# Attention probabilities divided by two engines: the second half of each head as a scaled copy on ScalarE

## What was changed

Half t = 0 is still divided by VectorE. Half t = 1 is multiplied by the reciprocal on ScalarE, as an activation of kind Copy whose scale is the column of `rden`. It stands in ScalarE's program after both exponentials of the next head and before the wait for the turn. Two semaphores are new: `den_inverted` from the reciprocal, on which VectorE (in place of its own step semaphore) and ScalarE wait, and `pn_second` from the scaled copy, on which TensorE waits beside `pn_done` before any of the four transposes.

```diff
@@ -952,6 +952,8 @@
                         ins.then_inc(S["e_done"], 1)
                 if i:
                     h = i - 1
+                    act.wait_ge(S["den_inverted"], h + 1)
+                    A(pr[h % 2][:, 1, :], pr[h % 2][:, 1, :], ACT.Copy, scale=rden[:, 1, h:h + 1]).then_inc(S["pn_second"], 1)
                     act.wait_ge(S["pt_done"], h + 1)
                     if h >= 4:
 
@@ -1597,10 +1599,9 @@
             def normalise(h):
 
                 dve.wait_ge(S["e_done"], 2 * h + 2)
-                link(dve.reciprocal(rden[:, :, h:h + 1], den[:, :, h:h + 1]))
-                for t in range(NT):
-                    ins = TS(pr[h % 2][:, t, :], pr[h % 2][:, t, :], rden[:, t, h:h + 1], None, ALU.mult)
-                ins.then_inc(S["pn_done"], 1)
+                dve.reciprocal(rden[:, :, h:h + 1], den[:, :, h:h + 1]).then_inc(S["den_inverted"], 1)
+                dve.wait_ge(S["den_inverted"], h + 1)
+                TS(pr[h % 2][:, 0, :], pr[h % 2][:, 0, :], rden[:, 0, h:h + 1], None, ALU.mult).then_inc(S["pn_done"], 1)
 
             for h in range(C_HEADS):
                 dve.wait_ge(S["s_done"], h // 2 + 1)
@@ -2239,6 +2240,7 @@
 
             def attn_turn(h):
                 pe.wait_ge(S["pn_done"], h + 1)
+                pe.wait_ge(S["pn_second"], h + 1)
                 if h >= 2:
                     pe.wait_ge(S["pt_copied"], h - 1)
                 for s_ in range(NT):
```

More of the change, by code:

```diff
@@ L318, in trunk @@
                 "w_done wdt_hi_done xg_hi_done xg_lo_done rstd_ready across_made across_copied ff_gate acc_rest y_clear acc_added v_evac gcur_done wdt_in wdt_lo_done win_evac win_in cmask_ready bias_made wr_in wr_ready "
-                "x_in gate_t0 t0_products x_ready xg_ready xs_copied xs_turned y_copied y_pe yhi ylo "
+                "x_in den_inverted pn_second gate_t0 t0_products x_ready xg_ready xs_copied xs_turned y_copied y_pe yhi ylo "
         ).split():
```

## The program it belongs to

```python
s = jnp.einsum('bhjqd,rbhjkd->bhjqrk', qb, kr).astype(jnp.float32) * scale
s = jnp.where(valid, s + bias.astype(jnp.float32)[None], -jnp.inf)
pr = jax.nn.softmax(s.reshape(Bsz, H, n_cb, NA_COL_BLOCK, kh * NA_KEY_COLS), axis=-1)
o = jnp.einsum('bhjqrk,rbhjkd->bhjqd', pr, vr)
```

## The kernel as it stood

| what | us |
|---|---|
| median of three runs | 1659.43 |
| lowest, highest run | 1659.09, 1993.88 |
| the profiled execution's own time | 1658.41 |
| its span in the profile | 1656.7 |
| TensorE, VectorE, ScalarE busy in the span | 1566.0, 1312.7, 1059.8 |
| mean granted clock of TensorE in the span | 0.97 |

### Its profile

How to read it: one execution, slowest core, us unless ns; L and a number is a source line. 1 busy time by engine, 2 the same in 40 slices (tenths; PEclk the granted TensorE clock), 3 DMA queues, 4 the chain that set the end, 5 groups by cost and what they waited for, 6 DMA issues and landing times.

```text
span 1656.7 us, 22177 instructions
## 1 busy us (share of the span) xinstructions
PE 1566.0 (95%) x8107; PEld 1329.9 (80%) x8107; DVE 1312.7 (79%) x1230; ACT 1059.8 (64%) x1003; POOL 70.1 (4%) x99
## 2 busy tenths in 40 slices
PE   6998889999898688999999999999999999999996
PEld 6987779999696367888888888888888888878875
DVE  4698665665755659889889889889889889889885
ACT  5555354434744557777777777777777777767774
POOL 3062010000000000000000000000000000000000
PEclk9998699999998889999999999999999999999999
DMA  9440267554545027999999999999999989999960
GB/s 302 149 132 28 78 169 250 178 202 158 200 156 177 2 83 261 377 377 354 378 356 321 373 383 356 374 332 346 379 375 358 377 329 354 377 338 341 384 258 26
DMA packets 201691, 445.27 MB, mean 269 GB/s; under 512 B 7182, under 2 KB 29946, under 8 KB 201642
## 3 DMA queue, kind: packets, MB, share of 16 engines
q1 hardware_dynamic: 199434, 437.34, 73.6%
q0 software_dynamic: 2208, 7.27, 1.8%
HBM read 443.51 MB, written 1.08 MB: 268 GB/s over the span
## 4 chain that ended last, share of the span: by engine, by line
PE 83%; DVE 11%; ACT 3%; issue 2%; DMA 1%; SPq 0%; DVEq 0%; POOL 0%; ACTq 0%
PE bank L1881 81%; DVE lo L1131 3%; PE bank L2347 1%; ACT hi L664 1%; DVE kT L1460 1%; DMA raw<-in_e_w_in 1%; DVE x L1194 1%; DVE nmax L1612 1%; DVE xn L1206 1%; DVE sc L1610 0%; PE bank L2246 0%; ACT hT_hi L709 0%; DVE hT_lo L1184 0%; DVE cout L1368 0%; DVE pr L1602 0%
## 5 line engine op out<-in xcount | busy, mean ns | idle before, releaser
L1131 DVE TENSOR_TENSOR lo<-raw,hi 128x2048 fp32r<-128x2048 f32 x415 | 950.1, 2295 | 209.6 <-ACT hi L664 209.2
L664 ACT ACTIVATE hi<-raw 128x2048 fp32r<-128x2048 f32 x415 | 795.6, 1919 | 354.7 <-PE bank L1881 351.5
L1881 PE MATMUL bank<-hi,he_hi 128*128 128x512 f32 x896 | 354.3, 395 | 4.4 <-DVE lo L1131 3.3
L1881 PE MATMUL bank<-hi,he_lo 128*128 128x512 f32 x896 | 349.4, 390 | 0.0
L1881 PE MATMUL bank<-lo,he_hi 128*128 128x512 f32 x896 | 348.9, 389 | 0.0
L1881 PEld LDWEIGHTS bank<-hi,he_hi 128*128 128x128 f32 x896 | 168.3, 188 | 39.3 <-DVE lo L1131 4.8
L1881 PEld LDWEIGHTS bank<-hi,he_lo 128*128 128x128 f32 x896 | 168.1, 188 | 35.8
L1881 PEld LDWEIGHTS bank<-lo,he_hi 128*128 128x128 f32 x896 | 168.4, 188 | 33.5
L1881 PE MATMUL bank<-hT_hi,hi 128*128 128x256 f32 x640 | 182.9, 286 | 1.3 <-DVE hT_lo L1184 1.3
L1881 PE MATMUL bank<-hT_lo,hi 128*128 128x256 f32 x640 | 182.0, 284 | 0.0
L1881 PE MATMUL bank<-hT_hi,lo 128*128 128x256 f32 x640 | 181.8, 284 | 0.0
(11 more groups left out here) (402 smaller groups left out, 1572.6 us busy)
## 6 DMA issues: line engine op xcount, KB each, us to landing
raw<-in_o_w_exp_gate SPq DMA_DIRECT2D x112, 1024.0 KB, 5.3
raw<-in_o_w_exp_up SPq DMA_DIRECT2D x112, 1024.0 KB, 5.3
raw<-in_o_w_exp_down SPq DMA_DIRECT2D x112, 1024.0 KB, 5.0
raw<-in_e_w_in SPq DMA_DIRECT2D x16, 1024.0 KB, 6.7
raw<-in_o_w_qkv SPq DMA_DIRECT2D x12, 1024.0 KB, 5.1
raw<-in_e_w_ffn_gate SPq DMA_DIRECT2D x11, 1024.0 KB, 5.8
raw<-in_e_w_ffn_up SPq DMA_DIRECT2D x11, 1024.0 KB, 5.4
raw<-in_e_w_ffn_down SPq DMA_DIRECT2D x11, 1024.0 KB, 5.6
```

The lines of the kernel that those rows point to most:

```text
L664: A(hi[u % SPLIT][:, :], raw[u % RAW][:, :], ACT.Copy).then_inc(S["hi_ready"], 1)
L1131: TT(lo[u % SPLIT][:, :], raw[u % RAW][:, :], hi[u % SPLIT][:, :].bitcast(F32), ALU.subtract).then_inc(S["lo_ready"], 1)
L1881: return pe.matmul(o, l, r, start=first, stop=last, skip_group_check=True)
```

## Expected

Two near-equal loops were taken to bound the attention stage, VectorE's 2.05 us a head and one through ScalarE and TensorE, 1.93. Terms 4.1 + 2.4 + 3.5 + 0.8 = 10.8 us gave 1670.2 us, range 1666.9 to 1676.7.

## On the chip

Change in run time: +0.51%.

| what | us |
|---|---|
| kernel before, median of nine runs | 1661.47 |
| kernel after, median of nine runs | 1668.22 |
| ratio, with its 95% interval | 1.0051 [1.0039, 1.0062] |
| the same in microseconds (ratio less one, times 1661.47) | +8.5 [+6.5, +10.3] |
| profiled execution after, own time and span | 1667.00, 1665.3 |

One run of the kernel before took 1993.88 us, in a slower state, and is left out of the ratio. The ratio isn't the quotient of the two medians, which stand 6.75 us apart; its interval holds that difference too. The kernel became half a per cent slower; the forecast was +10.8 us. The windows of the stage come first, in the columns of the earlier trace rows; in this execution it runs from 529.54 us (first exponential) to 586.01 us (last output product).

A forecast was written before the change was run, and what follows sets the result against it.

The forecast's parts named there:

- Two loops of almost equal length: Neighbourhood attention, per head: VectorE's loop 2.05 us; exponential, division, turn, copy out 1.93; the change shortens the first, lengthens the second.
- The scaled copy: ScalarE, behind both next-head exponentials: starts 1.00 us after the first one's start (s), takes 0.50 us; reciprocal wait free.
- Plain heads at the full clock: Six heads (5, 6, 10, 12, 13, 14) paced by VectorE's loop: spacing 2.05 to 2.74 us, 4.1 us more.
- Serial heads: Three heads with the attention output split (7, 11, 15): spacing 4.73 to 5.53 us, 2.4 us more.
- Heads at the lower clock: Five heads (2, 3, 4, 8, 9) with TensorE at the lower clock: 3.20 us each, 3.5 us more.
- The tail: From exponential 15 to the last output product: all hangs on the first turn, 0.80 us later.
- The sum over the stage: Neighbourhood attention, first exponential to last output product: 4.1 + 2.4 + 3.5 + 0.8 = 10.8 us longer.
- What the stage loses, the kernel loses: Behind the attention stage: TensorE runs unbroken for 23.13 us, weight buffers already full, so nothing wins the 10.8 us back.
- VectorE's loop shortens and the rest hides: Rival: ScalarE's copy is done before TensorE needs it; about 3 us faster, 1656 us; chance 0.03.
- The clock at the lower level throughout: Rival: TensorE stays at the lower clock all through the attention stage; 15.0 us slower in all, 1674.4 us; chance 0.15.
- The dear copy: Rival: the scaled copy costs its upper bound, 0.17 us more in 15 places, 2.6 us, 1672.8 us; chance 0.08.
- The hidden change: Rival: ScalarE takes the copy within its wait for the turn at no cost; near 1659 us; chance 0.02.

The follow-up runs named there:

- e2: Kernel before plus a same-size scaled copy on ScalarE, same queue place, into a tile nobody reads; VectorE divides both halves: ratio 1.0000, 0.0 us.
- e1: The change with the scaled copy between the next head's two exponentials instead of behind both: ratio 1.0032, +5.3 us against the kernel before.
- e3: The change with both halves multiplied on ScalarE in two scaled copies, none divided by VectorE: ratio 1.0111, +18.4 us against the kernel before.
- e4: The change with ScalarE's copy out of the turned head one head later, behind exponentials and scaled copy: ratio 1.0028, +4.6 us against the kernel before.
- e8: The change with copy out and VectorE's part of the attention output split each one head later: ratio 0.9963, -6.1 us against the kernel before.
- e11: e8 with a third buffer for the probabilities and each pair's scores issued one turn earlier: ratio 0.9941, -9.8 us against the kernel before.
- e7: Kernel before, without the change, with copy out and VectorE's part of the split each one head later: ratio 0.9933, -11.1 us.
- e10: e8, still two probability buffers, with each pair's scores issued one turn earlier: ratio 1.0000, 0.0 us against the kernel before.
- e12: The change with third probability buffer and earlier scores, copy out and split left in place: ratio 1.0116, +19.2 us against the kernel before.
- e6: Kernel before, without the change, with VectorE's part of the attention output split one head later: ratio 0.9941, -9.8 us.
- e5: Kernel before, without the change, with ScalarE's copy out of the turned head one head later: ratio 1.0005, +0.8 us.

## Looking back

### Why the prediction was right, and where it was off

The median of 1668.22 us is 2.0 below the 1670.2 forecast and inside the range, and the direction was right; the difference of 8.5 us is smaller than the 10.8 forecast. That the time itself came so close is partly luck: the median of the kernel before was 1659.43 us over three runs, from which I reckoned, and 1661.47 over nine. By its steps:

*Two loops of almost equal length.* Right, and shown: a copy of the same size costs nothing where no turn waits for it (e2) and three fifths where the turn comes half a microsecond earlier (e1); with a second copy, which brings the turn 0.35 us later still, the cost is about twice as large, in part by the clock (e3). The cost goes with the start of the turn, not with ScalarE's load.

*The scaled copy.* 0.50 us taken, 0.494 measured; its start at s + 1.00, measured s + 0.98; its wait for the reciprocal costs nothing. The estimate from the Trainium skill (ScalarE: Activation LUTs, What ACT_TABLE_LOAD costs) was 492 ns: the trace agrees. The turn was put at s + 1.55; its weight load starts there and its first transpose at s + 1.58.

*Plain heads at the full clock*, 2.74 us forecast: 2.73 and 2.74 in four of the six. Heads 12 and 13 took 2.85 and 3.19: TensorE had stood idle for 3.85 us before the turn at 567.35, and this time the clock fell after that standstill as well (0.77 from 565 to 570 us, 0.50 from 568 us on). The six sum to 16.98 us, 0.5 more than forecast.

*Serial heads*, 5.53 us forecast: 5.53 in all three.

*Heads at the lower clock*, 3.20 us: four at 3.20 to 3.24, and head 2 only 2.79, as the clock was still up there. Together 15.6 us, 0.4 less than forecast.

*The tail*, +0.80 us: 586.01 - 580.06 = 5.95 after 5.50, +0.45. The second turn ran partly at the higher clock (0.75 us and not 1.12). This term was sized too large by 0.35 us.

*The sum over the stage*, +10.8 us: +10.7. The two clock terms erred in opposite directions, and their cancelling is luck.

*What the stage loses, the kernel loses.* This is the step that doesn't close. The ratio gives 8.5 us, at most 10.3, and the stages of the two profiled executions differ by 10.7. The parts outside the stage are 1658.41 - 45.77 = 1612.6 us before and 1667.00 - 56.47 = 1610.5 after; over the profiled executions of e1, e2 and e4 to e8 they run from 1609.5 to 1617.5 us with no change in them. So the 2 us lie within what the rest of the kernel varies by, and also the stage of the kernel before may be longer in other executions than in the profiled one. Which of the two it is stays open.

*The rivals.* "VectorE's loop shortens and the rest hides": VectorE's loop did shorten (masked scores 1.78 us apart at heads 2 and 3, where nothing held them), and nothing hid. The prediction let this rival's copy end by s + 0.9, "where VectorE's second half ends now"; by the earlier trace rows that half ends at 562.85, s + 0.70, which makes the rival weaker still. The Trainium skill (Perfetto Trace Analysis, Optimizing Scalar/DVE Operations) says that moving work from a saturated VectorE to ScalarE may make sense. In no run here did it make the kernel faster: e11 has the shorter spacing, 1.86 us for 2.05, and is level with e7. The clock at the lower level throughout: not with the change (0.78 over the stage, 0.79 before), but in e3. The dear copy: no, 0.494 us. The hidden change: no.

The expectations of e4 and e8 failed because I followed one wait behind the late turn and not every one. There are three: the copy out in ScalarE's queue, the buffer of probabilities, and the scores in TensorE's queue. Those of e10 and e12 failed because the scores, put ahead, made the turn itself late. In e6 and e7 I had sized the standstills and what the clock gives back too small, and in e5 I had overlooked what TensorE's lower level would take.

### What to carry to other kernels

An engine that shows idle time may have it in the middle of a loop with another engine. Before work is given to it, write down when the result is needed and what stands ahead in its queue: here the copy, behind both exponentials, could not start before s + 1.00, and the turn had started at s + 0.75. A result that ties two engines to one consumer comes as late as the later of them; 0.27 us saved on VectorE bought 0.80 us of delay. The better lever stood beside it in the same profile: three standstills of VectorE, one call moved by one head, -9.8 us.

### What the runs showed of the hardware

A standstill reaches past itself through TensorE's clock. The kernel before went to the lower of the two levels near the end of the stage, after TensorE had been idle for 4.08 us: its first turn behind exponential 15 took 1.11 us and the output product behind it 1.98. In e6, where TensorE was idle for 1.39 us at that place, the clock kept 1.00 and the same two took 0.65 and 1.08 us. And in e3, with the turn 0.35 us later than with the change, TensorE was at the lower level in every turn of the stage: 0.52 over 60 us, where the change had 0.78 over its stage. How late a turn must be for that, no run shows.
